# Unread products of TensorE ahead of two waits in the attention units of a hybrid mixer

### What does this kernel compute?

```python
def masked_softmax(s, mask):
    s = jnp.where(mask, s, NEG_INF)
    e = jnp.where(mask, jnp.exp(s - jnp.max(s, -1, keepdims=True)), 0.0)
    return e / jnp.maximum(jnp.sum(e, -1, keepdims=True), 1e-30)

# each unit, 4 heads of 64, queries in blocks of 128
s = jnp.einsum('bqhd,bkhd->bhqk', qb, kb).astype(jnp.float32) * scale
p = masked_softmax(s, mask)
o = jnp.einsum('bhqk,bkhd->bqhd', p.astype(v.dtype), v)
```

### What does the change do?

A helper `keep_busy(bank)` issues two products of the identity with a block of turned queries (128 rows, 256 columns) into a PSUM bank; nobody reads them, and the next real product into the bank overwrites them. `transposes` and `products` each call it once per unit. In both, the wait that frees the bank now comes first, then the two products, and then the wait for the data.

```diff
+                def keep_busy(bank):
+
+                    for _ in range(2):
+                        pe.matmul(ps[:, bank, 0:S], C["ident"], T[:, NQ0, :], start=True, stop=True)
+
                 def transposes(u):
-                    pe.wait_ge(kept, u + 1)
                     if u >= 1:
                         pe.wait_ge(a_copied, u)
+                    keep_busy(4)
+                    pe.wait_ge(kept, u + 1)
                     for kt, w in key_tiles(u):
...
                 def products(u):
-                    pe.wait_ge(a_copied, u + 1)
                     if u >= 2:
                         pe.wait_ge(finished, u - 1)
+                    keep_busy(6 + u % 2)
+                    pe.wait_ge(a_copied, u + 1)
                     kts = key_tiles(u)
```

### What does the profiler show before the change?

The page is one execution under the profiler, slowest core; times in us unless marked ns, Lnnn a source line. Parts: engine busy times, 40 slices in busy tenths (PEclk is TensorE's granted clock), DMA queues, the critical chain, the costliest instruction groups (busy, mean ns, idle before and its releaser), DMA issues. The chain is left out here.

```text
span 3102.6 us, 28820 instructions
## 1 busy us (share of the span) xinstructions
PE 2222.7 (72%) x10955; PEld 1445.6 (47%) x10955; DVE 1327.2 (43%) x3203; ACT 475.0 (15%) x1280; POOL 998.8 (32%) x1060
## 2 busy tenths in 40 slices
PE   8999999999999899997972375182684606740154
PEld 7855768758746778674872142021241202420011
DVE  0004440010015520055689625768319694099700
ACT  1002430000003510032282100100200102000000
POOL 0000000000000000000057756666655566567774
PEclk9999789999999799997986688696797857975588
DMA  7453314444543235443379999999999999999998
GB/s 234 148 153 120 124 55 145 167 149 145 158 152 112 75 109 163 164 163 109 123 311 409 409 409 409 408 409 409 409 409 409 410 409 409 409 392 410 409 409 322
DMA packets 324009, 833.68 MB, mean 269 GB/s; under 512 B 32841, under 2 KB 137985, under 8 KB 323872
## 3 DMA queue, kind: packets, MB, share of 16 engines
q0 software_dynamic: 152064, 553.72, 44.8%
q1 hardware_dynamic: 171808, 278.13, 26.2%
HBM read 830.12 MB, written 1.05 MB: 268 GB/s over the span
## 5 line engine op out<-in xcount | busy, mean ns | idle before, releaser
L2026 POOL DMA_INDIRECT arena<-in_f_u,arena x528 | 496.2, 940 | 1798.7 <-POOLq L175 1568.6
L2180 DVE CUSTOM_DVE_ANT_0 arena<-arena,ps 128x1024 f32<-128x1024 f32 x528 | 630.3, 1220 | 89.9 <-DMA arena<-in_f_u,arena 71.0
L281 PE MATMUL ps<-xT,arena 128*128 128x256 f32 (+1 forms) x3104 | 613.1, 360 | 7.8 <-DMA arena<-in_ffn_w 4.1
L2033 POOL DMA_INDIRECT arena<-in_f_v,arena x528 | 502.4, 952 | 277.4 <-PE ps L2597 133.0
L281 PEld LDWEIGHTS ps<-xT,arena 128*128 128x128 f32 x3104 | 545.7, 191 | 75.3 <-issue 4.9
L2597 PE MATMUL ps<-arena 128*32 128x512 f32 x2048 | 326.4, 766 | 235.3 <-DMA arena<-in_f_v,arena 235.1
L318 PE MATMUL ps<-arena 128*128 128x512 f32 x704 | 304.0, 593 | 5.9 <-PEq L175 5.9
L299 DVE TENSOR_TENSOR arena<-arena,ps 128x256 f32<-128x256 f32 x88 | 37.1, 421 | 585.0 <-ACT arena L293 585.0
L2597 PEld LDWEIGHTS ps<-arena 128*32 128x32 f32 x2048 | 72.3, 127 | 429.5 <-issue 428.2
L2576 PE MATMUL ps<-const_ident,arena 128*128 128x128 f32 x4 | 1.8, 447 | 311.0 <-DVE arena L2191 311.0
L318 PEld LDWEIGHTS ps<-arena 128*128 128x128 f32 x704 | 133.0, 190 | 171.4 <-issue 171.4
(11 more groups left out here) (343 smaller groups left out, 2231.6 us busy)
## 6 DMA issues: line engine op xcount, KB each, us to landing
arena<-in_ffn_w SPq DMA_DIRECT2D x92, 1024.0 KB, 7.8
arena<-in_ffn_w SPq DMA_DIRECT2D x20, 2048.0 KB, 8.1
arena<-in_f_wq SPq DMA_DIRECT2D x48, 512.0 KB, 7.4
arena<-in_a_pw_w SPq DMA_DIRECT2D x10, 2048.0 KB, 8.0
arena<-in_w_kv SPq DMA_DIRECT2D x32, 512.0 KB, 8.1
arena<-in_f_u,arena POOLq DMA_INDIRECT x528, 16.1
arena<-in_f_v,arena POOLq DMA_INDIRECT x528, 19.0
arena<-in_w_out SPq DMA_DIRECT2D x4, 2048.0 KB, 7.9
```

Of the source, the lines that this page charges most:

```text
L281: mm = pe.matmul(ps[:, 4 + f % 4, j * S + c0:j * S + c0 + n], w[:, c, f % 2 * P:f % 2 * P + P], xT[:, c, c0:c0 + n], start=(c == 0), stop= ...
L2026: pool.indirect_dma_start(m.rows[:, slot, :], None, u_table, at).then_inc(rows_full[slot], 16)
L2033: pool.indirect_dma_start(m.rows[:, slot, :], None, v_table, at).then_inc(rows_full[slot], 16)
L2180: dve.tensor_tensor_reduce(m.rows[:, slot, :], m.rows[:, slot, :], ps[:, 6:8, :].rearrange("p b n -> p (b n)"), 1.0, 0.0, ALU.mult, ALU.ad ...
```

### How fast was the old version?

| | us |
|---|---|
| time, median of 3 runs | 3098.01 (3097.25 to 3098.38) |
| profiled execution, its own time | 3104.42 |
| span of the profiled execution | 3102.6 |
| TensorE busy (PE) | 2222.7 (72%) |
| TensorE weight loads (PEld) | 1445.6 (47%) |
| VectorE busy (DVE) | 1327.2 (43%) |
| ScalarE busy (ACT) | 475.0 (15%) |
| GpSimd busy (POOL) | 998.8 (32%) |

### What happened to the run time?

The kernel needs nearly the same time, 0.23% more.

| | before | changed |
|---|---|---|
| median of 15 runs (us) | 3098.38 (3097.1 to 3103.75) | 3105.34 (3104.14 to 3109.13) |
| ratio, 95% interval | 1 | 1.0023 (1.0015 to 1.003) |
| profiled span (us) | 3102.6 | 3103.4 |
| first pass of the unit loop (us) | 46.6 | 48.75 |
| second pass of the unit loop (us) | 44.5 | 48.73 |

The changed kernel takes 7.0 us more. The two profiled spans differ by 0.8 us only, because the execution of before that was profiled is itself 6 us above the median. Its first pass starts 4.2 us later than that of the changed kernel (375.37 against 371.21 us), although the instructions ahead of it are the same. So the spans aren't compared here. The loop passes are: they are longer by 2.15 and 4.23 us, 6.4 us together. That is one execution of each kernel.

The account below looks back on a forecast made before the run. TensorE sets the pace: 28 us of work plus 17.5 us of unread products, some 2 us of start and 1 us of waits give passes of about 49 and 48.5 us; some 7 us stay: 3105 us, range 3090 to 3135.

Parts of the forecast that it names:

- The price: Unit loop's two passes: 40 added products a pass, about 0.44 us each, 17.5 us a pass at full clock.
- That wide products would keep the clock full: Unit loop: wide products in the gaps could keep TensorE's clock full; a pass's work is then 28 + 17.5 = 45.5 us.
- The opening: Start of a pass in the unit loop: some 2 us added until the clock rises.
- The waits that remain: Each pass of the unit loop: 1 us of TensorE waits remains after the change.
- that the calls in `products` hide nothing behind the softmax: Unit loop: that semaphore has been waited for already in the transposes ahead, so these calls fill no wait; no size given.
- That the loss would reach the end: Behind the unit loop: weights are loaded ahead, almost no DMA in the loop, so its loss, some 7 us, reaches the end.
- The prediction's way to a faster kernel: Unit loop: clock full from the first unit, late units shrink with no wait instead; two passes of some 42 us, 3091 us.

### Why was the prediction right, and where a term was off?

- The main cause. The 7 us are the difference of two larger amounts. In the first pass TensorE was busy 42.5 of 46.6 us before at a mean clock of 0.66. That is 42.5 x 0.66 = 28.1 us of work at full clock, 14.4 us lost to the low clock and 4.1 us of waiting. The change added 40 products of 256 columns, took all 4.1 us of waiting away and brought the clock loss down to 48.75 x 0.07 = 3.4 us: 4.1 + 14.4 - 3.4 = 15.1 us came back, 11.0 of them by the clock, and 17.3 us were paid, so the pass grew by 2.2 us (46.6 to 48.75). The second pass went the same way with less waiting to fill (2.7 us), from 44.5 to 48.73 us. Together that is 6.4 us, read from one execution of each kernel, beside the 7.0 us of the medians. The price is measured by itself: with four unread products per call instead of two, the time rose by 34.1 us for 80 products. The gain is shown as well: with half of the unread products, the clock stayed at 0.92 to 0.96 and the kernel took 3090.8 to 3091.6 us in three variants, 7 to 8 us under the kernel before.
- The price was forecast as 0.44 us a product and 17.5 us a pass, from a product of 512 columns at full clock. It measured 0.43 us and 17.3 us. This term carried the forecast.
- That wide products would keep the clock full, which was forecast as the likely case, came true from the third call on: 1.00 from 378 us to the end of the first pass. The Trainium skill, in "TensorE: Matmul & The Clock Gate", section "Part 1: The HAM clock gate", says that throttled is the default state and that activity releases it. The trace agrees as far as the direction goes, with 0.66 before and 0.93 after. It doesn't agree for a stretch of 15 us in the second pass before, shown at the end, in which TensorE was busy without a gap and granted 0.50.
- The opening, forecast as some 2 us until the clock rises, was under-sized: 6.79 us at a mean clock of 0.52 lose 3.3 us. The waits that remain, forecast as 1 us, were over-sized: none remained. The two errors nearly cancel, and the passes came out at 48.75 and 48.73 us where 49 and 48.5 were forecast. That the time, 3105.34 us, fell so close to the 3105 us forecast is in part luck.
- One step missed: that the calls in `products` hide nothing behind the softmax, because its semaphore has been waited for already. They shorten the next wait for it. With these calls alone, two of the waits ahead of a transposition took 0.57 and 0.98 us at full clock; in the variant with calls in the first two units alone, where the units around them have no calls, the same two took 1.43 and 1.84 us. Each is shorter by 0.86 us, the length of the two unread products (2 x 0.43 us): TensorE reaches the wait later by that much, while the softmax goes on on the other engines. With these calls alone TensorE still waited 2.9 us in the first pass. The step moved the forecast little, as 1 us of waits was allowed for.
- It also wasn't said that calls at one of the two places would do for the clock. With the calls ahead of the transpositions alone the kernel took 3090.8 us, with those ahead of the products by the values alone 3091.6 us.
- That the loss would reach the end held: behind the loop, to the start of the next part, both traces take 31.2 us (421.97 to 453.14 and 419.96 to 451.14 us), and a difference of 14.6 us in the passes of two variants is the same 14.6 us in their times.
- The prediction's way to a faster kernel with all 40 products, full clock from the first unit and two passes of some 42 us, contradicts its own sum: 28 us of work and 17.5 us of unread products are 45.5 us of TensorE in a pass even with nothing lost, which is 91 us for both passes and no faster than before (91.1 us). So with 40 products a pass the change could at best come out even. It did not reach that either, as the first 6.8 us stayed at the low clock. The 3091 us named for that case were reached only with 20 products a pass.
- Left open: whether the new order of the waits has a small effect by itself. Without any unread product it took 3100.88 us with an interval of 0.9998 to 1.0017, which holds no change as well as 5 us more.

### What carries over to other kernels?

Unread products that hold TensorE's clock are a purchase (here products of the identity with 256 columns, ahead of the transpositions and of the products by the values in each unit of the attention loop): count the busy time at full clock that the stretch holds (busy times mean granted clock), add the full price of each product on an engine that sets the pace, and compare with the stretch as it is. Then look for the smallest number that still holds the clock. Here 40 products a pass lost 7 us, 20 won 7 to 8 us at either place, and 8 at the start alone took 2 us less, with an interval that ends at no change. A product needn't stand right ahead of a wait to fill it: placed earlier, it still took its 0.86 us off the next one.

### What did the runs show that had not been expected?

- TensorE busy without a gap can stay at the low clock. Busy time by window, kernel before, in its second pass, with scores, transpositions and products by the values, of 15 to 256 columns:

```profile
1050.00:1055.00 5.00, 5.00 (x24) 4.47 (x25) 2.80 (x9) 2.56 (x12) 0.00 (x0) 0.50 0.00 0
1055.00:1060.00 5.00, 5.00 (x29) 4.11 (x25) 3.15 (x8) 1.41 (x6) 0.00 (x0) 0.50 0.02 3
1060.00:1065.00 5.00, 5.00 (x24) 4.06 (x23) 2.91 (x12) 3.14 (x16) 0.00 (x0) 0.50 0.00 2
```

  It is busy for all 15 us and granted 0.50. With 20 products of 256 columns put into each pass ahead of the products by the values, and 2.9 us of waiting left in the first pass, the mean there was 0.92. So the busy share of the profile doesn't tell what clock will be granted.
- Short waits don't always end the full clock. It outlasted waits of 0.57 and 0.98 us where unread products stood around them, with the calls ahead of the products by the values alone. With calls in the first two units alone it fell around a wait of 1.43 us in the first pass, and outlasted the same wait in the second: the eight records behind it took 1.00 us, and the fall came after them, while TensorE was busy. So the wait isn't what decides by itself; what does is left open. The Trainium skill, in "TensorE: Matmul & The Clock Gate", section "A second HAM failure mode: psum-queue depth-cycling", tells of short idle times between groups of matmuls, in a bf16 kernel, with which the clock swings between its two levels. The kernel before does swing (0.50 from 380 to 390 us, 0.99 from 397 to 402 us and 0.50 from 412 to 417 us); the waits alone don't explain it, as the waits of 0.57 and 0.98 us show.
- The same instructions ahead of the loop, at 345 to 359 us, took 9.57 us in one profiled execution and 11.79 us in another. Timeline of TensorE, changed kernel and then kernel before:

```profile
345.69 9.57 PE L826 MATMUL ps<-arena 64*64 64x15 f32 x128
```

```profile
347.29 11.79 PE L826 MATMUL ps<-arena 64*64 64x15 f32 x128
```

  These 128 records of 15 columns run where the granted clock falls: 0.96 in 340 to 350 us and 0.50 in 350 to 360 us before, 1.00 and 0.52 in the changed kernel, where they start 1.6 us earlier. The six other profiled executions took 9.5 to 9.7 us for them, so the long one is that of the kernel before, whose execution was 6 us above the median. The 2.2 us are about half of the 4.2 us by which its loop starts later. Ahead of the loop the instructions are the same, so such a difference comes between executions, and one profiled span can't judge a change of this size.
